# A streaming-encoder block on 8 cores: sums ahead of the shift, x rows behind slabs, one w_ff2 slab earlier, first rows turned by transfers

## The chip, the cores and the metric

The kernel runs on all 8 cores of one Trainium2 chip. Each core computes one batch element by itself; no core talks to another. The time is the device time in microseconds (us) of the slowest core, and lower is better.

## The reference, cut to what matters

One layer over x of 2048 tokens by 1024 channels per core. The parts that matter here, with `h` the normed and modulated rows:

```
mod = silu(c) @ ada_w + ada_b                      # 6 vectors of 1024
h   = rmsnorm(x) * (1 + sc_m) + sh_m
u, q, k, v, g, gates = split(h @ w_in)             # 512 x5, then 2 x 1024
y   = mixer(u: windowed sums 2, 4, 8, 16;  q, k, v, g: chunkwise retention)
x   = x + gt_m * rmsnorm(merged @ w_out)
h   = rmsnorm(x) * (1 + sc_f) + sh_f
x   = x + gt_f * rmsnorm(relu(h @ w_ff1)**2 @ w_ff2)
```

## The kernel before, in words

The kernel is written engine by engine. Each engine runs one list of instructions in program order, and semaphores tie the lists together. `Queue.wait_ge` is a wait on a semaphore, so whatever stands behind a wait on its engine waits as well. Tokens are handled in 16 row tiles of 128 (`NT`) and four blocks of 512 (`NB`). Weights come as slabs, 512 columns of w_in, ada_w, w_out or w_ff1 or 512 rows of w_ff2, 1 MB each once cast to bf16. GpSimd (POOL) issues all slabs, in an order written out by hand in `pool_program`. SyncE (SP) issues all rows: x, the residual, the output and the rows that are turned.

**The start.** SP loads x row tiles (L282); in the kernel before, tiles 0 to 5 go at once, tile 6 waits for the second ada_w slab (`l_a1`), tile 8 for w_u (`l_u`). POOL issues two ada_w slabs and w_u. Per tile, ScalarE squares and sums (`square`, L895), POOL makes the root (L369, L373), VectorE scales into `xnb` (`xn_scale`, L1076), TensorE turns the tile (`x_turn`, L563), and VectorE multiplies it by the modulation into `hT` (`h_scale`, L1119). VectorE's list there is h_scale(0), then h_scale(1), xn_scale(4), h_scale(2), xn_scale(5), and so on. TensorE's list is x_turn(0 to 5), then the wait for `l_u`, then 16 units of w_u (`u_unit`, L576) with x_turn(6 to 15) between them. x_turn(t) waits for h_scale(t - 2). ScalarE squares tile 8 + n behind its copy of unit n.

**Sums, shift and retention.** After the u units TensorE does 16 units with w_g (L588), with two ada_w slabs (L557) and a small product for a bias (L618) between them. VectorE meanwhile does the windowed sums of the four blocks (`pool_start`, L1166 and L1168, and `pool_rest`, L1135 and L1150), adds the shift to blocks of `hT` (`shift`, L1184), and then starts rope (L1218, L1221) of the retention loop. In that loop TensorE projects q, k and v of a tile (L626). The q product of tile 1 waits until VectorE has roped q of tile 0, and rope waits for the sums of all four blocks.

```
for n in range(NB): dc in range(8): gate half_units; b >= 1: w_out(t) after every second dc
ff1(0) with w_out(12..15) between its units; ff2_pair(); ff2(0, 2), ff2(0, 3); ff1(1); ff2(1, .) ...
```

**Gates, w_out and the rows for the second half.** The gate stage is L705 and L720, and w_out is L785. For each row tile t of the mixer's result `y_back(t)` (VectorE, L1354, L1358) makes the new residual, `f_front(t)` (ScalarE, L996) its squares and `f_back(t)` (VectorE, L1381) the normed row in bf16. Rows 4 to 15 are stored to `rows` in HBM (`row_store`, L317) and later read back turned by DMA transposes (`turn_rows`, L330). Rows 0 to 3 are turned on TensorE in block 2 (`early_back`, eight transposes per tile into PSUM bank 6, L563), and evacuated by ScalarE (`h2_evac`, L1004) and VectorE (`evac5`, L1344) into `h2E`. w_out(t) of block 2 waits for that evacuation.

**The feed-forward part.** `ff1(b)` is 32 units of w_ff1 (L828), each with relu on ScalarE (L1037) and a square on VectorE (L1415). In block 0, w_out(12 to 15) stand behind units `YF`, and f_front and f_back of rows 11 to 15 behind units `FF`, which begins with 0. `ff2_pair` (L848) then takes two row tiles through the w_ff2 slabs in the order `W2ORDER`, and `ff2` (L869) the other 14. In POOL's list slabs 4, 1 and 3 of w_ff2 are issued between rows 12 to 15 (L473), and 6, 5 and 7 once the last rows are stored (`rs0`, `rs1`), with 5 also behind w_out's end (`pe_y`) and 7 behind ff1(0).

Of the kernel before, what the change touches and what calls it, by code (L numbers as in the profile page):

```python
# [11 lines left out]
AF = mybir.ActivationFunctionType  # L12
# [5 lines left out]
NT = 16  # L18
# [37 lines left out]
class Queue:  # L56
# [16 lines left out]
    "pe_gate pe_br pe_y pe_h2 pe_f1 "  # L73
    "act_sq act_sin act_u act_g act_qk act_v act_S act_on act_fold act_esc "
    "act_ysq act_relu act_h2 act_fsq "
# [8 lines left out]
def build():  # L84
# [25 lines left out]
    with es:  # L110
# [159 lines left out]
        def row_no(t):  # L270
            return 16 * ((t - 4) // 2 + 1)

        def sp_program(eng):
            q = Queue(eng)
            eng.dma_start(out=cc[:], in_=cc_d).then_inc(sem["cc_l"], 16)
            for t in range(NT):
                if t == 6:
                    q.wait_ge(sem["l_a1"], 16)
                if t >= 8:
                    q.wait_ge(sem["l_u"], 16)  # L280
                    q.wait_ge(sem["dve_xnb"], t - 7)
# [31 lines left out]
            def row_store(t):  # L313
                q.wait_ge(sem["dve_xn"], t + 1)
                if t >= 6:
# [3 lines left out]
            def turn_rows(b):  # L319

                for s_ in range(2):
                    q.wait_ge(sem[f"rs{s_}"], row_no(14 + s_))
                if b < 3:
                    q.wait_ge(sem["pe_y"], NT)
                else:
                    q.wait_ge(sem["pe_f1"], 64)
                if b > 1:
                    q.wait_ge(sem["turned"], 128 * (b - 1))
                for k in range(8):
                    eng.dma_start_transpose(out=h2T[b % 2][:, k, :], in_=row_d[b * 512:(b + 1) * 512, k * 128:(k + 1) * 128]  # L330
                                            ).then_inc(sem["turned"], 16)

            res_load(0, x_d)
            for t in range(NT):
# [3 lines left out]
                if t >= 5:  # L338
                    row_store(t - 1)
            row_store(15)  # L340
            res_load(NT, x1_d)
            for b in range(NB):
                for tl in range(4):
                    n = NT + b * 4 + tl
                    if tl == 0 and b < 3:
                        turn_rows(b + 1)
# [12 lines left out]
        def pool_program(eng):  # L359
# [154 lines left out]
            for tl in range(4):  # L514
                y_power(12 + tl)
                f_power(12 + tl)
# [10 lines left out]
            q.wait_ge(sem["pe_y"], NT)  # L527
            w2_load(5)
# [18 lines left out]
        def pe_program(eng):  # L547
# [241 lines left out]
            def early_back(tl):  # L789

                q.wait_ge(sem["dve_xn"], tl + 1)
                q.wait_ge(sem["dve_ytmp"], 4 + tl)
                transposes(psb(6), ROWS[tl], 8).then_inc(sem["pe_h2"], 1)

            for b in range(NB):
                for dc in range(8):
# [4 lines left out]
                    if b == 2 and dc % 2 == 0:  # L801
                        early_back(dc // 2)
                    if b and dc % 2:
# [82 lines left out]
        def act_program(eng):  # L886
# [113 lines left out]
            def h2_evac(n, bank, dst):  # L1000
                q.wait_ge(sem["pe_h2"], n + 1)
                pv = psb(bank)
                for c in range(3):
                    ins = eng.activation(out=dst(c), in_=pv[:, c * 128:(c + 1) * 128], func=AF.Identity,  # L1004
                                         scale=af[:, c:c + 1], bias=sf[:, c:c + 1])
                ins.then_inc(sem["act_h2"], 1)

            for b in range(NB):
                for dc in range(8):
# [6 lines left out]
                    if b == 2 and dc % 2 == 0:  # L1016
                        tl = dc // 2
                        h2_evac(tl, 6, lambda c: h2E[:, c, tl * 128:(tl + 1) * 128])
# [5 lines left out]
            for b in range(NB):  # L1024
# [4 lines left out]
                if b == 0:  # L1029
                    q.wait_ge(sem["rs0"], row_no(6))  # L1030
                    q.wait_ge(sem["rs1"], row_no(7))
# [23 lines left out]
        def dve_program(eng):  # L1055
# [133 lines left out]
            pool_rest(0)  # L1189
            q.wait_ge(sem["pe_ada"], 4)  # L1190
# [7 lines left out]
            pool_start(1)  # L1198
# [3 lines left out]
            pool_rest(1)  # L1202
            pool_start(2)
# [138 lines left out]
            def evac5(pv, dst, a_t, s_t, name):  # L1342
                for c in range(3, 8):
# [152 lines left out]
```

## Time and profile before

| | |
|---|---|
| runs of the kernel before | 927.97, 928.09, 947.96 us; median 928.09 |
| the profiled execution | 926.38 us |
| its span on the slowest core (core 0) | 924.8 us |
| spans of cores 0 to 7 | 924.8, 917.7, 917.4, 924.3, 919.9, 923.7, 923.6, 918.4 us |
| TensorE matmul busy, core 0 | 854.5 us, 92% of the span |
| VectorE, ScalarE, GpSimd busy | 430.0, 292.7, 165.0 us |
| share of the last chain that is TensorE | 75% |

The span runs from the first to the last instruction of a core. The profiled execution is 1.6 us longer than its span. TensorE's busy time says where it had work, and its waits say where the rest went.

### The profile page before, as it was taken

The page shows a single profiled execution, that of the slowest core. Times are in us where ns is not written, and L with a number is a line of the kernel's source. Part 1 is how long each engine was busy: PE and PEld are TensorE (multiplying, and loading weights), DVE is VectorE, ACT ScalarE, POOL GpSimd, SP SyncE. Part 2 cuts the span into 40 slices and gives each one's busy share as a digit, 9 for nine tenths or more (in the row PEclk, how much of TensorE's full clock was granted, in tenths as well). Part 3 has the DMA queues.
Part 4 walks back from the last instruction along what each step waited for, and adds up shares of the span by engine and source line. Part 5 has one row for each costly group of instructions (what it writes and reads, how often), then busy time and mean ns, then how long its engine had stood idle before and what let it go on. Part 6 is the DMA issues. An engine that isn't in the chain of part 4 may idle for free.

```text
span 924.8 us, 13495 instructions; the slowest of 8 cores (917.4 to 924.8 us)
## 1 busy us (share of the span) xinstructions
PE 854.5 (92%) x4651; PEld 410.4 (44%) x4738; DVE 430.0 (46%) x748; ACT 292.7 (32%) x540; POOL 165.0 (18%) x303
## 2 busy tenths in 40 slices
PE   0589869999899999999899989999999999999996
PEld 0345435555444444444344434444444444444442
DVE  3674977777643555555445303433134322153122
ACT  3351425565622334433334301232003310133101
POOL 3160046666500121111211100000000000000000
PEclk9999979999999999999999999999999999999999
DMA  8999976836595119353299994310124001210021
GB/s 204 170 238 156 126 103 100 120 52 99 80 187 87 71 66 191 129 126 114 69 199 196 191 166 125 106 31 1 46 88 95 1 1 63 75 46 1 2 91 45
DMA packets 65219, 93.81 MB, mean 101 GB/s; under 512 B 15728, under 2 KB 47744, under 8 KB 65152
## 3 DMA queue, kind: packets, MB, share of 16 engines
q0 software_dynamic: 37664, 43.13, 32.9%
q1 hardware_dynamic: 27488, 49.81, 17.2%
q8 instruction: 39, 0.64, 0.3%
q14 instruction: 28, 0.23, 0.1%
HBM read 112.97 MB, written 19.93 MB: 144 GB/s over the span
## 4 chain that ended last, share of the span: by engine, by line
PE 75%; DMA 11%; DVE 7%; issue 3%; ACT 2%; POOL 1%; DVEq 0%; POOLq 0%; ACTq 0%; SPq 0%
PE ps L869 21%; PE ps L828 19%; PE ps L705 12%; PE ps L720 6%; PE ps L626 5%; PE ps L785 5%; DMA w_u<-w_in 4%; DMA w<-w_ff 3%; DMA xs<-x 2%; PE ps L576 2%; PE ps L588 1%; PE ps L563 1%; DMA x1d<-xs 1%; DVE hT L1184 1%; PE ps L557 1%
## 5 line engine op out<-in xcount | busy, mean ns | idle before, releaser
L869 PE MATMUL ps<-w,hidden 128*128 128x512 bf16 x877 | 193.0, 379 | 1.0
L828 PE MATMUL ps<-h2T,w 128*128 128x512 bf16 x753 | 165.5, 379 | 0.8
L869 PEld LDWEIGHTS ps<-w,hidden 128*128 128x128 bf16 x896 | 87.7, 98 | 105.7
L1415 DVE TENSOR_TENSOR hidden<-relu 128x512 bf16<-128x512 f32 x128 | 87.4, 690 | 96.6 <-ACT relu L1037 96.6
L1037 ACT ACTIVATE relu<-ps 128x512 f32<-128x512 f32 x128 | 76.3, 597 | 135.6 <-PE ps L828 121.7
L828 PEld LDWEIGHTS ps<-h2T,w 128*128 128x128 bf16 x768 | 75.1, 98 | 90.6 <-issue 0.5
L990 ACT ACTIVATE junk<-ps 128x1024 bf16<-128x1024 f32 x31 | 31.7, 1024 | 252.2 <-PE ps L869 166.6
L369 POOL TENSOR_SCALAR stat<-stat 128x1 f32<-128x1 f32 x47 | 13.1, 278 | 551.4 <-ACT junk L990 484.2
L1354 DVE SCALAR_TENSOR_TENSOR tmp<-ps,stat,coef_f 128x1024 f32<-128x1024 f32 x15 | 19.3, 1284 | 178.2 <-POOL stat L373 178.1
L963 ACT ACTIVATE esc<-ps,cc 128x512 f32<-128x512 f32 x64 | 43.9, 687 | 84.7 <-PE ps L705 84.6
L705 PE MATMUL ps<-hT,gate 128*128 128x512 bf16 x247 | 59.5, 379 | 1.6 <-DVE esc L1280 1.1
L705 PE MATMUL ps<-hT,gate_sg 128*128 128x512 bf16 x249 | 59.9, 379 | 0.4
L1280 DVE TENSOR_TENSOR esc<-esc,ps 128x512 f32<-128x512 f32 x64 | 42.7, 683 | 35.2 <-PE ps L720 34.4
L828 PE MATMUL ps<-h2T_early,w 128*128 128x512 bf16 x250 | 56.2, 379 | 3.0 <-ACT relu L1037 2.7
L785 PE MATMUL ps<-wo,mergedT 128*128 128x512 bf16 x252 | 57.7, 379 | 0.2
L1354 DVE SCALAR_TENSOR_TENSOR tmp<-ps,stat,coef_m 128x1024 f32<-128x1024 f32 x16 | 20.5, 1284 | 69.5 <-POOL stat L373 69.5
L1358 DVE TENSOR_TENSOR xs<-xs,tmp 128x1024 f32<-128x1024 f32 x31 | 38.0, 1225 | 6.4 <-DVE tmp L1354 5.6
L626 PE MATMUL ps<-w_q,hT 128*128 128x512 bf16 x127 | 31.7, 393 | 9.1 <-DVE mq L1221 8.9
L828 PEld LDWEIGHTS ps<-h2T_early,w 128*128 128x128 bf16 x256 | 24.8, 98 | 33.6 <-issue 4.7
L785 PEld LDWEIGHTS ps<-wo,mergedT 128*128 128x128 bf16 x256 | 25.0, 98 | 30.2 <-issue 0.2
L705 PEld LDWEIGHTS ps<-hT,gate_sg 128*128 128x128 bf16 x256 | 25.0, 98 | 29.7
L705 PEld LDWEIGHTS ps<-hT,gate 128*128 128x128 bf16 x256 | 24.8, 98 | 30.2 <-issue 1.3
(168 smaller groups left out, 990.6 us busy)
## 6 DMA issues: line engine op xcount, KB each, us to landing
w<-w_ff POOLq DMA_DIRECT2D x16, 1024.0 KB, 25.4
xr<-x SPq DMA_DIRECT2D x16, 512.0 KB, 10.4
xs<-x SPq DMA_DIRECT2D x16, 512.0 KB, 3.7
x1d<-xs SPq DMA_DIRECT2D x16, 512.0 KB, 5.4
xs<-x1d SPq DMA_DIRECT2D x16, 512.0 KB, 3.2
out<-xs SPq DMA_DIRECT2D x15, 512.0 KB, 2.6
adaP<-ada_w POOLq DMA_DIRECT2D x4, 1024.0 KB, 20.5
w_u<-ada_w POOLq DMA_DIRECT2D x3, 1024.0 KB, 10.8
```

The costliest lines, as they stand in the source:

```text
L626: ins = eng.matmul(ps[:, bank, :], lhsT=hT[:, t // 4, k, (t % 4) * 128:(t % 4 + 1) * 128], rhs=w_[:, k, :], start=k == 0, stop=k == 7)
L705: ins = eng.matmul(ps[:, gb, :], lhsT=gates_w[g][a_][:, k, off:off + 128], rhs=hT[:, b, k, :], start=k == 0, stop=k == 7)
L720: ins = eng.matmul(ps[:, rb, :], lhsT=w_[:, j * 2 + a_, off:off + 128], rhs=src[:, b, j, :], start=j == 0, stop=j == 3)
L785: ins = eng.matmul(ps[:, yb + half, :], lhsT=mergedT[:, b % 2, c, tl * 128:(tl + 1) * 128], rhs=wo_slab[half][:, c, :], start=c == 0, stop ...
L828: ins = eng.matmul(ps[:, 4 + f % 2, :], lhsT=w1[s_][:, k, fo:fo + 128], rhs=h_t[:, k, :], start=k == 0, stop=k == 7)
L869: ins = eng.matmul(ps[:, yb + half, :], lhsT=hidden[:, f, tl * 128:(tl + 1) * 128], rhs=w2[s_][:, f % 4, half * 512:(half + 1) * 512], sta ...
L963: eng.activation(out=esc[m % 4][:], in_=ps[:, BANKS[PAIR[m]][0], :], func=AF.Sigmoid, bias=cc[:, CC_BG + g * 8 + dc:CC_BG + g * 8 + dc + 1 ...
L1037: eng.activation(out=relu_sc[min(b, 1)][f % 2][:], in_=ps[:, 4 + f % 2, :], func=AF.Relu).then_inc(sem["act_relu"], 1)
L1280: eng.tensor_tensor(out=esc[m % 4][:], in0=esc[m % 4][:], in1=ps[:, BANKS[PAIR[m]][1], :], op=ALU.mult).then_inc(sem["dve_e"], 1)
L1354: eng.scalar_tensor_tensor(out=tmp[:], in0=ps2(bank), scalar=stat[:, c0 + 2:c0 + 3], in1=coef[:], op0=ALU.mult, op1=ALU.mult).then_inc(sem ...
L1358: eng.tensor_tensor(out=xs[n % 2][:], in0=xs[n % 2][:], in1=tmp[:], op=ALU.add).then_inc(sem["dve_y"], 1)
L1415: eng.tensor_tensor(out=hidden[:, f, :], in0=relu_sc[min(b, 1)][f % 2][:], in1=relu_sc[min(b, 1)][f % 2][:], op=ALU.mult).then_inc(sem["dv ...
```

## The change

Seven edits.

1. VectorE: the sums of block 1 (`pool_start(1)`, `pool_rest(1)`) move ahead of the wait for the two ada_w slabs, and `pool_start(2)` takes the old place of `pool_start(1)`.
2. SP: x tile 2 and what follows waits for the first ada_w slab (`l_a0`), x tile 4 and what follows for w_u (`l_u`).
3. Rows 0 to 3 are stored and turned by DMA transposes too: SP stores row t - 1 from t = 1, and issues two of the eight transposes of block 0 in each of t = 5 to 8.
4. `early_back`, `h2_evac` and `evac5` go, on TensorE, ScalarE and VectorE, with w_out's wait. VectorE scales the turned block 0 in block 3 instead, four slices at dc = 4 and four at dc = 6 (L1404 before is the same operation).
5. All rows use the four buffers `xnE`; ff1(0) waits for that scaling.
6. `FF` begins with 2 instead of 0.
7. w_ff2's slab 5 is issued behind y_power(15) and w_out's end, ahead of f_power(15); `W2ORDER` takes 5 ahead of 6.

```diff
-        ROWS = [xn[t % 2] if 4 <= t < 8 else xnE[t % 4] for t in range(NT)]
-        W2ORDER = (0, 2, 4, 1, 3, 6, 5, 7)
+        ROWS = [xnE[t % 4] for t in range(NT)]
+        W2ORDER = (0, 2, 4, 1, 3, 5, 6, 7)
-        FF = (0, 7, 13, 19, 25)
+        FF = (2, 7, 13, 19, 25)
...
             for t in range(NT):
-                if t == 6:
-                    q.wait_ge(sem["l_a1"], 16)
+                if t == 2:
+                    q.wait_ge(sem["l_a0"], 16)
+                if t == 4:
+                    q.wait_ge(sem["l_u"], 16)
                 if t >= 8:
-                    q.wait_ge(sem["l_u"], 16)
                     q.wait_ge(sem["dve_xnb"], t - 7)
...
+                if b and k == 0:
+                    q.wait_ge(sem["turned"], 128 * b)
+                eng.dma_start_transpose(out=(h2T[b % 2] if b else h2E)[:, k, :],
+                                        in_=row_d[b * 512:(b + 1) * 512, k * 128:(k + 1) * 128]).then_inc(sem["turned"], 16)
...
                 res_store(t, x1_d)
-                if t >= 5:
+                if t >= 1:
                     row_store(t - 1)
+                if 5 <= t < 9:
+                    turn_rows(0, 2 * (t - 5))
+                    turn_rows(0, 2 * (t - 5) + 1)
...
             for tl in range(4):
                 y_power(12 + tl)
+                if tl == 3:
+                    q.wait_ge(sem["pe_y"], NT)
+                    w2_load(5)
                 f_power(12 + tl)
...
             w2_load(6)
-            q.wait_ge(sem["pe_y"], NT)
-            w2_load(5)
...
-            def early_back(tl):
-
-                q.wait_ge(sem["dve_xn"], tl + 1)
-                q.wait_ge(sem["dve_ytmp"], 4 + tl)
-                transposes(psb(6), ROWS[tl], 8).then_inc(sem["pe_h2"], 1)
...
-                        if b == 2:
-                            q.wait_ge(sem["dve_h2"], dc // 2 + 1)
                         w_out(t, 6)
...
-                q.wait_ge(sem["dve_h2"], b + 4)
+                q.wait_ge(sem["dve_h2"], b + 1)
...
             pool_start(0)
             pool_rest(0)
+            pool_start(1)
+            pool_rest(1)
             q.wait_ge(sem["pe_ada"], 4)
...
-            pool_start(1)
+            pool_start(2)
             q.wait_ge(sem["pe_gb"], 1)
...
-            pool_rest(1)
-            pool_start(2)
             pool_rest(2)
             shift(0)
...
-                if 6 <= t < 8:
-                    q.wait_ge(sem[f"rs{t % 2}"], row_no(t - 2))
-                elif 8 <= t < 12:
-                    q.wait_ge(sem["pe_h2"], t - 7)
-                elif t >= 12:
+                if t >= 4:
                     q.wait_ge(sem[f"rs{t % 2}"], row_no(t - 4))
...
+                    if b == 3 and dc in (4, 6):
+                        scale_rows(0, (0, 4) if dc == 4 else (4, 8))
```

## Rows read from the trace of the kernel before

**Rows 1.** TensorE's waits: releaser, us in total, times, longest.
```profile
PE ps L626 <- DVE mq L1221: 8.9, 1, 8.9
PE ps L848 <- DMA w<-w_ff: 4.4, 3, 2.1
PE ps L828 <- ACT relu L1037: 2.7, 2, 2.4
```
**Rows 2.** Stretches of core 0: us, PE busy (count), PEclk, DMA share, GB/s.
```profile
109.00:130.00 21.00, 11.86 (x51) 0.76 0.58 81
...
525.00:558.00 33.00, 28.50 (x130) 1.00 1.17 159
```
**Rows 3.** The same view, core 1, one stretch.
```profile
525.00:558.00 33.00, 33.00 (x154) 1.00 0.83 154
```
**Rows 4.** Timeline 86 to 130: start, us, engine, instruction, [idle before <- releaser].
```profile
86.26 0.23 DVE L1060 COPY modsb<-ps 128x4 f32<-128x4 f32 x2 [8.07 <-PE ps L557]
...
92.24 0.16 DVE L1200 COPY gb<-ps 128x4 f32<-128x4 f32 x1 [2.83 <-PE ps L618]
...
98.20 0.68 DVE L1166 TENSOR_TENSOR pooledT<-ua 128x512 bf16<-128x512 f32 x1
...
98.80 1.79 DVE L1168 TENSOR_TENSOR treeA<-ua 128x1578 f32<-128x1578 f32 x1
...
112.33 1.89 PE L626 MATMUL ps<-w_v,hT 128*128 128x512 bf16 x8
...
121.73 0.68 DVE L1218 TENSOR_TENSOR mq<-ps,cos_t 128x512 f32<-128x512 f32 x1
...
123.15 1.87 PE L626 MATMUL ps<-w_q,hT 128*128 128x512 bf16 x4 [8.93 <-DVE mq L1221]
...
129.84 0.39 PE L646 MATMUL ps<-qkT 128*128 128x128 bf16 x4
```
**Rows 5.** Timeline 346 to 347, TensorE: the first early_back and what follows.
```profile
346.08 0.61 PE L563 MATMUL ps<-cb,xnE 128*128 128x128 bf16 x8
...
346.53 1.89 PE L705 MATMUL ps<-hT,gate 128*128 128x512 bf16 x8
```
**Rows 6.** Timeline at ff1(0)'s start.
```profile
458.89 1.06 ACT L996 ACTIVATE junk<-xs 128x1024 bf16<-128x1024 f32 x1 [3.11 <-DVE xs L1358]
...
460.93 3.61 PE L828 MATMUL ps<-h2T_early,w 128*128 128x512 bf16 x16 [2.39 <-ACT relu L1037]
```
**Rows 7.** DMA issues at 526 to 530: count, KB each, median us to landing.
```profile
w<-w_ff POOLq DMA_DIRECT2D x3, 1024.0 KB, 20.7
```
**Rows 8.** DMA issues of the page, w_u alone.
```profile
w_u<-w_in POOLq DMA_DIRECT2D x1, 1024.0 KB, 36.3
```
**Rows 9.** Stretch 24 to 31: PE, PEld, DVE, ACT, POOL busy, PEclk, DMA, GB/s.
```profile
24.00:31.00 7.00, 1.23 (x47) 1.18 (x45) 3.69 (x5) 3.24 (x5) 1.47 (x4) 1.00 1.15 169
```
**Rows 10.** The chain that ended last: start, us, what; x tile 8 and an h_scale.
```profile
39.97 4.84 DMA xr<-x
47.98 1.23 DVE hT L1119
```
**Rows 11.** Timeline, first u unit, VectorE's scaling of tile 8, TensorE's turn of it.
```profile
40.36 3.19 PE L576 MATMUL ps<-hT,w_u 128*128 128x512 bf16 x7 [0.64 <-DMA w_u<-w_in]
...
47.31 0.75 DVE L1076 TENSOR_SCALAR xnb<-xr,srs 128x1024 bf16<-128x1024 f32 x1 [2.42 <-POOL srs L373]
...
49.34 0.61 PE L563 MATMUL ps<-cb,xnb 128*128 128x128 bf16 x8 [1.39 <-DVE hT L1119]
```
**Rows 12.** DMA transposes, all 24: issue ns min/median/max, first and last start; landing.
```profile
L330 SPq DMA_TRANSPOSE h2T<-rows x24: 1161/1262/9918, 526.9 to 711.4; - x24
...
DMA to landing us min/median/max: 2.6/3.5/23.0
```
**Rows 13.** Timeline, SP's store of row 7 and VectorE's f_back of row 9.
```profile
417.80 0.39 SPq L317 DMA_DIRECT2D rows<-xn  x1
...
433.75 0.75 DVE L1381 TENSOR_SCALAR xnE<-xs,stat 128x1024 bf16<-128x1024 f32 x1 [0.92 <-POOL stat L373]
```

More of the change, by code:

```diff
@@ L270, in row_no @@
         def row_no(t):
-            return 16 * ((t - 4) // 2 + 1)
+            return 16 * (t // 2 + 1)
         def sp_program(eng):
@@ L345, in sp_program @@
                     if tl == 0 and b < 3:
-                        turn_rows(b + 1)
+                        for k in range(8):
+                            turn_rows(b + 1, k)
                     if n + 1 < 2 * NT:
@@ L800, in pe_program @@
                             half_unit(m + g)
-                    if b == 2 and dc % 2 == 0:
-                        early_back(dc // 2)
                     if b and dc % 2:
@@ L998, in f_front @@
                 q.wait_ge(sem["act_fsq"], t + 1)
[L1000 to L1006, printed above, removed]
             for b in range(NB):
@@ L1340, in dve_program @@
             eng.tensor_copy(out=crow[:], in_=ps[0:8, 6, 0:256]).then_inc(sem["dve_crow"], 1)
-            def evac5(pv, dst, a_t, s_t, name):
-                for c in range(3, 8):
-                    ins = eng.tensor_scalar(out=dst(c), in0=pv[:, c * 128:(c + 1) * 128], scalar1=a_t[:, c:c + 1],
-                                            scalar2=s_t[:, c:c + 1], op0=ALU.mult, op1=ALU.add)
-                ins.then_inc(sem[name], 1)
             def y_back(n, bank, coef, name):
@@ L1382, in f_back, with scale_rows @@
                                   op0=ALU.mult).then_inc(sem["dve_xn"], 1)
+            def scale_rows(b, part=(0, 8)):
+                h_t = h2T[b % 2] if b else h2E
+                q.wait_ge(sem["turned"], 128 * b + 128)
+                for k in range(*part):
+                    ins = eng.tensor_scalar(out=h_t[:, k, :], in0=h_t[:, k, :], scalar1=af[:, k:k + 1],
+                                            scalar2=sf[:, k:k + 1], op0=ALU.mult, op1=ALU.add)
+                if part[1] == 8:
+                    ins.then_inc(sem["dve_h2"], 1)
             for b in range(NB):
@@ L1392, in dve_program @@
                         f_back(b * 4 - 5 + dc // 2)
-                    if b == 2 and dc % 2 == 0:
-                        tl = dc // 2
-                        q.wait_ge(sem["act_h2"], tl + 1)
-                        evac5(psb(6), lambda c: h2E[:, c, tl * 128:(tl + 1) * 128], af, sf, "dve_h2")
+                    if b == 3 and dc in (4, 6):
+                        scale_rows(0, (0, 4) if dc == 4 else (4, 8))
                     if b and dc % 2:
@@ L1399, in dve_program @@
                         y_back(t, 6, coef_m, "coef0")
-            def scale_rows(b):
-                q.wait_ge(sem["turned"], 128 * b)
-                for k in range(8):
-                    ins = eng.tensor_scalar(out=h2T[b % 2][:, k, :], in0=h2T[b % 2][:, k, :], scalar1=af[:, k:k + 1],
-                                            scalar2=sf[:, k:k + 1], op0=ALU.mult, op1=ALU.add)
-                ins.then_inc(sem["dve_h2"], 1)
             for b in range(NB):
```

25 lines of the change are left out of this document (7 added, 18 removed).

## Prediction

> **What bounds the kernel now.** I read the spans of the cores first, then the page's busy shares and chain, then TensorE's waits, then the timeline around each wait, and last the DMA issues. TensorE is busy 92% of the span and is three quarters of the last chain, so what counts is where it stands still or runs slowly. Outside the start, three waits are long enough to matter [rows 1]: 8.9 us for VectorE's rope, 4.4 us for slabs of w_ff2, 2.7 us for a relu. The first also costs clock. In the 21 us around it the granted clock averages 0.76 [rows 2], which is (1 - 0.76) x 2 x 21 = 10.1 us at 1.2 GHz instead of 2.4 GHz: eight matmuls take 1.89 us before the wait and four take 1.87 us behind it [rows 4]. The second wait is there on some cores only. In the same stretch core 1 is busy for the whole 33.0 us, core 0 for 28.50, with a DMA share of 0.83 against 1.17 [rows 2, 3]. Core 0 is one of four that end near 924 us, the other four end near 918. The metric is the slowest core, so I sum for core 0.
>
> **Sums of block 1 ahead of the shift.** VectorE stands idle for 8.07 us until the ada_w product is done, and for 2.83 us before the bias copy [rows 4]. A block's sums cost 2.39 us for the first part (98.20 to 98.80 + 1.79) and 5.9 us for the rest (end of the bias copy, 92.3, to 98.20): 8.25 us. Now block 1 fills the 8.07 us with 0.2 us over, and block 2's first part fills the place in front of the bias copy as block 1's did. Nothing is added or removed, but behind the copy one block less stands ahead of rope: rope's first operation moves from 121.73 to 113.5 and the q product of tile 1 from 123.15 to 114.9. TensorE's own three projections of tile 0 end at 112.33 + 1.89 = 114.2, so some 0.7 us of wait is left, and the limit after that is TensorE. The gain is 8.25 us.
>
> With 0.7 us of wait instead of 8.9 I expect no fall of the clock. From 123.15 to the scores of tile 0 at 129.84 [rows 4] stand 16 projections, 8 small turns and a wait for k's rope. If all 16 ran at half rate for want of clock, that is 16 x (0.47 - 0.24) = 3.7 us, by 1.87 us for four and 1.89 for eight. At least nothing is gained, if k's rope sets the pace. I take the middle of 0 and 3.7, lowered to 1.7 us because rope of k and POOL's addition behind it must come in between. Sum of this edit: 10.0 us, bounds 8.25 and 12.
>
> **First rows turned by transfers.** TensorE loses four early_backs. One costs 0.45 us (346.08 to 346.53), since the gate matmuls follow it without a gap [rows 5]: 1.8 us. The evacuations that go (12 on ScalarE, 20 on VectorE) lay beside TensorE, as do the eight scalings that come: each is at most the 0.75 us of an f_back, which has twice the columns [rows 13], and VectorE is 46% busy. SP gets four row stores and eight transposes on the queue that also carries the residual's loads. At the median issue of 1.26 us a pair takes 2.5 us and lands 3.5 us later [rows 12]. The last pair can go at about 418.2, behind the store of row 7, and the first scaling comes behind f_back of row 9 at 434.5 [rows 13]. 418.2 + 2.5 + 3.5 = 424.2 leaves 10 us. So I count these at nothing; without that cover VectorE stops in its list, TensorE's banks aren't freed, and every us of it is a us of the end.
>
> The Trainium skill's "Advanced Engine Details and Errata", section X-Bar Transpose (TRN2), says that transpose DMAs are as fast as regular ones. By the rows the median transpose is quick to land, but one issue took 9.9 us and one landing 23 us [rows 12]; by the page the margin would be as I count it and the slower rival below would have no chance, by the rows it keeps a small one.
>
> **f_front(11) two units later.** The relu of unit 1 stands behind f_front(11), which waits 3.11 us for the residual, and TensorE waits 2.39 us for it [rows 6]. With relus 1 and 2 ahead of it, the residual is there when ScalarE gets to it. VectorE's f_back(11) moves two units too, which holds back x loads by about a us; they wait for stores anyway. I take 2.4 us, bounds 0 (the wait comes back two units on, or at a later row whose x load is late) and 2.7 [rows 1].
>
> **Slab 5 of w_ff2 earlier.** Three slabs are issued together at about 527 to 530 and land 20.7 us later in the median [rows 7]. One is now issued at w_out's end, some 17 us sooner, and only two are behind the stores. But TensorE comes to them 2.4 us sooner too, by the edit before, and core 0's DMA is full (share 1.17) [rows 2], so the same bytes have to pass. Only what the early slab moves in otherwise slack DMA time is gained. Bounds: 0, and the 4.5 us between core 0 and core 1 (33.0 - 28.50) [rows 2, 3]. I take 2.5 us, a little over the middle, since the late slabs on core 0 are late by only a few us.
>
> **x rows behind slabs.** This edit works against the start. w_u lands at 3.5 + 36.3 = 39.8 [rows 8], TensorE's first u unit starts at 40.36 [rows 11]. Without x in flight the DMA wrote 169 GB/s [rows 9]: a slab of 1.05 MB takes 6.2 us, and as it reads twice that in f32 (338 GB/s), an x tile of 0.52 MB, read once, takes 1.55 us. Four tiles (4 to 7) no longer run ahead of w_u, so it lands 4 x 1.55 = 6.2 us sooner, at 33.6. The other bound: three slabs are 18.6 us, and if all of the other 21.2 us were the eight tiles, one would be 2.65 us and w_u would land at 29.2. I take 33, near the first.
> But x_turn(4) and (5) stand in TensorE's list ahead of the wait for w_u, and their tiles are only issued once w_u has landed. Tile 8 shows that path: 4.84 us to landing (39.97 to 44.81) [rows 10], xnb from 47.31 for 0.75 us [rows 11], that is 8.1 us from issue. Then VectorE's list puts h_scale(2), xn_scale(5), h_scale(3): 1.2 + 0.75 + 1.2 [rows 10, 11], and x_turn(5), eight turns at the low clock, about 1 us, with some 0.2 us for semaphores. The first u unit starts 12.5 us behind w_u's landing: 45.5, 5.1 us later than now. TensorE's wait of 1.39 us for tile 8 [rows 11] goes, since rows flow ahead of it. Loss 3.7 us. With w_u at 29.2 it is 0 (41.7 - 40.4 - 1.4), with 33.6 and no wait regained 5.7.
>
> **The sum.** -10.0 - 1.8 - 2.4 - 2.5 + 3.7 = -13.0 us. Against the profiled execution's 926.4 us that is 913.4. The median of the runs lies 1.7 us above that execution, so I forecast 914.0 us. The bounds added up give 926.4 - 8.25 - 1.8 + 5.7 = 922 and 926.4 - 12 - 1.8 - 2.7 - 4.5 = 905.4. A measurement of this kernel tells about 2%, 18.6 us, from no change, so the forecast is within it, on the fast side.
>
> **Rivals.**
> - *The start costs nothing and slab 5 gives all.* w_u lands near 29 and all of the 4.5 us goes. For it: eight tiles and three slabs don't fill 39.8 us at the rates above (18.6 + 12.4 = 31.0), so what fills the rest may shrink too. Against: the first slab can't start earlier. 914.0 - 3.7 - 2.0 = 908.3.
> - *The DMA sets the time up to the last w_ff2 slab.* The bytes ahead of it are the same, so it lands when it did, and neither the relu's 2.4 us nor the slab's 2.5 shows. For it: the share of 1.17 on core 0. Against: core 1's 0.83 in the same stretch. 914.0 + 4.9 = 918.9.
> - *Slower: the transposes hold up VectorE in block 3.* Should each of the eight take the longest issue, 9.9 us [rows 12], the last pair is issued by 418.2 + 19.8 = 438.0 and lands at 461, 26.5 us behind the 434.5 at which VectorE wants them. TensorE stops with it: 914.0 + 26.5 = 940.5. It makes the kernel slower than 928.1 once the landing comes 14 us behind 434.5, at 448.6. Against: that issue was taken beside three slabs in flight; here one w_ff1 slab at most is.
> - *The sums' edit does not do what it says,* because rope then waits for something else. Only the clock's 1.7 us and half of the 8.25 would come: 914.0 + 5.8 = 919.8. Against: everything else that rope and the q product need is there by 114.2.
>
> **How the numbers follow.** Chances: forecast 0.55, start and slab 0.2, DMA 0.14, sums 0.06, transposes 0.05. The range takes in the bounds of the sum and the three middle rivals and leaves out most of the last: 906 to 922. Faster by over 2% is below 909.5: the first rival, most of it, and the forecast's own tail: 0.2. Slower by over 2% needs the transposes near their worst: 0.03. The rest, 0.77, is within 2%.
>
> **What would show it.** VectorE's 8.07 us ahead of the modulation's copy are gone, the q product of tile 1 starts some 8 us earlier relative to the end of the g units, and the granted clock around it is 1.0. The first u unit starts near 45.5, and the last one ends 3 to 4 us later than at 77.7. No L563 from `xnE` stands in block 2, and the scalings in block 3 show no wait. The relu wait of 2.39 us is gone, and the L848 waits on the slowest core are 1 to 3 us. The forecast is wrong if the first u unit starts by 42, if the clock still falls behind g, or if a DMA wait stands before the scaling.

## The result and the profile after

The changed kernel takes 916.15 us (median of four runs, 915.67 to 917.48). Its ratio to the kernel before is 0.9874, 95% interval 0.9851 to 0.9898, or 11.7 us of 928. Its profiled execution took 915.67 us. Runs in which the cores of a die ran at a lower granted clock, and some per cent longer, are left out of every time and ratio from here on. The forecast was 914.0 with a range of 906 to 922: the time lies in the range and on the right side, and 2.1 us of the gain are missing.

The cores of the changed kernel, from the view of the cores:

```profile
core 0: 913.6 us, clock 0.998
core 1: 909.6 us, clock 0.998
core 2: 914.1 us, clock 0.996
core 3: 908.6 us, clock 0.998
```

Before, four cores ended near 924 us and four near 918. Now the spread is 5.5 us, and core 2 is the slowest. TensorE's waits there, and below them one wait of core 0 in the kernel before:

```profile
PE ps L568 <- DVE xnb L1057: 18.8, 2, 13.1
PE ps L568 <- DVE hT L1100: 15.9, 6, 6.2
PE ps L843 <- DMA w<-w_ff: 3.3, 2, 2.1
PE ps L631 <- DVE mq L1202: 0.6, 1, 0.6
```

```profile
PE ps L563 <- DVE hT L1119: 6.5, 6, 2.4
```

Of the three waits of [rows 1], rope's 8.9 us is 0.6, the relu's is gone, and the slabs' is still 3.3. The waits for `hT` ahead of the turns in the start have grown from 6.5 to 15.9 us. From the first and last instructions of each stage, core 0 of before beside core 2 of after (the slowest of each):

| stage | before, us | after, us | difference |
|---|---|---|---|
| first u unit starts at | 40.4 | 45.3 | +4.9 |
| first q product at | 108.9 | 112.6 | +3.7 |
| retention's projections, length | 129.2 | 119.1 | -10.1 |
| gates to the start of ff1(0) | 215.1 | 213.3 | -1.8 |
| ff1(0) | 72.2 | 69.1 | -3.1 |
| ff2_pair | 32.5 | 32.9 | +0.4 |
| the rest of the feed-forward part | 358.9 | 359.1 | +0.2 |

The first row lies inside the second. From the second on, the differences add up to -10.7 us, as between the spans (924.8 and 914.1).

**Sums.** VectorE's timeline, core 2 (start, us, instruction, idle before it):

```profile
90.22 0.22 DVE L1041 COPY modsb<-ps 128x4 f32<-128x4 f32 x2
...
95.99 0.16 DVE L1183 COPY gb<-ps 128x4 f32<-128x4 f32 x1 [2.62 <-PE ps L623]
```

The copy that stood behind 8.07 us of idling [rows 4] now has no idle time before it; block 1's sums fill the hole. On TensorE's timeline the q product of tile 1 comes at once:

```profile
118.55 1.89 PE L631 MATMUL ps<-w_q,hT 128*128 128x512 bf16 x8 [0.59 <-DVE mq L1202]
120.27 0.39 PE L568 MATMUL ps<-cb,qrot 128*128 128x128 bf16 x4
```

Eight matmuls take 1.89 us here; before, four took 1.87. The same 21 us of the two stages, and the pair's stretch, from the view of stretches (us, PE busy and count, PEld, DVE, ACT, POOL, granted clock, DMA share, GB/s):

```profile
112.60:133.60 21.00, 19.59 (x123) 9.89 (x122) 16.60 (x43) 8.30 (x20) 12.45 (x19) 1.00 0.88 127
514.00:547.00 33.00, 29.68 (x130) 12.80 (x128) 0.73 (x2) 1.71 (x3) 1.80 (x4) 0.95 1.10 175
```

The clock of 0.76 [rows 2] is 1.00 in the first. In the second, core 2 is busy for 29.7 us of 33, the DMA share is 1.10, and the clock is 0.95.

**Slabs.** Core 2's timeline around `ff2_pair`:

```profile
501.00 0.81 POOL L477 DMA_DIRECT2D w<-w_ff  x1
...
519.49 1.56 POOL L477 DMA_DIRECT2D w<-w_ff  x2 [12.32 <-DMA rows<-xnE]
...
536.15 3.61 PE L843 MATMUL ps<-w,hidden 128*128 128x512 bf16 x16 [1.22 <-DMA w<-w_ff]
541.87 5.30 PE L843 MATMUL ps<-w,hidden 128*128 128x512 bf16 x16 [2.10 <-DMA w<-w_ff]
```

Slab 5 goes out at 501.0, 18.5 us ahead of the other two, and is no longer waited for; 6 and 7 still are. Every core now spends 29.8 to 32.9 us in the pair, where one without a wait takes 27.6. Before, it was 27.6 to 33.0, and four cores had 28.3 or less. The mean of the eight went from 30.0 to 30.8. Core 0 of the kernel before, through the same slabs:

```profile
543.36 3.61 PE L848 MATMUL ps<-w,hidden 128*128 128x512 bf16 x15 [0.51 <-DMA w<-w_ff]
549.09 3.61 PE L848 MATMUL ps<-w,hidden 128*128 128x512 bf16 x16 [2.12 <-DMA w<-w_ff]
554.46 3.61 PE L848 MATMUL ps<-w,hidden 128*128 128x512 bf16 x16 [1.76 <-DMA w<-w_ff]
```

It waits 4.4 us, and core 2 of the changed kernel 3.3. But behind its last wait core 2's sixteen matmuls take 5.30 us instead of 3.61, at the lower clock, so its pair is no shorter.

**Start.** First a row of the DMA issues of the first 6 us, then core 2's timeline from x tile 4 on:

```profile
w_u<-w_in POOLq DMA_DIRECT2D x1, 1024.0 KB, 29.1
```

```profile
37.32 1.06 ACT L890 ACTIVATE junk<-xr 128x1024 bf16<-128x1024 f32 x1 [5.30 <-DMA xr<-x]
...
41.71 1.01 PE L568 MATMUL ps<-cb,xnb 128*128 128x128 bf16 x8 [6.20 <-DVE hT L1100]
...
44.47 1.01 PE L568 MATMUL ps<-cb,xnb 128*128 128x128 bf16 x8 [1.75 <-DVE hT L1100]
...
45.27 2.19 PE L581 MATMUL ps<-hT,w_u 128*128 128x512 bf16 x5
```

w_u, issued at 3.5, lands at 32.6 instead of 39.8 [rows 8], but TensorE waits for `x_turn(4)` and `x_turn(5)`, whose tiles were only issued behind it. The first u unit starts at 45.3 instead of 40.36 [rows 11].

**Turned rows.** The transposes of block 0 and VectorE's scaling of them, from the line's view and the timeline:

```profile
L330 SPq DMA_TRANSPOSE h2T_early<-rows x8: 1247/1448/3773, 368.3 to 411.6; - x8
```

```profile
425.54 0.75 DVE L1352 TENSOR_SCALAR xnE<-xs,stat 128x1024 bf16<-128x1024 f32 x1 [0.92 <-POOL stat L377]
426.21 1.37 DVE L1359 TENSOR_SCALAR h2T_early<-h2T_early,af,sf 128x512 bf16<-128x512 bf16 x4
```

The last is issued at 411.6, and the scaling at 426.2 has no idle time before it.

### The profile page after: what moved, and what is told of

The parts are those of the page before. It is cut to its first block, busy times and chain, and to the rows that moved or that the text cites. A ratio compares the mean times of both kernels' runs of the same rounds, so it can differ in the third digit from the quotient of the medians.

```text
span 914.1 us, 13501 instructions; the slowest of 8 cores (908.6 to 914.1 us)
## 1 busy us (share of the span) xinstructions
PE 855.5 (94%) x4706; PEld 408.3 (45%) x4706; DVE 427.5 (47%) x736; ACT 288.3 (32%) x528; POOL 162.8 (18%) x303
## 3 DMA queue, kind: packets, MB, share of 16 engines
q0 software_dynamic: 37664, 43.13, 32.9%
## 4 chain that ended last, share of the span: by engine, by line
PE 80%; DMA 7%; DVE 6%; issue 2%; ACT 2%; POOL 2%; DVEq 0%; POOLq 0%; ACTq 0%; SPq 0%
PE ps L823 23%; PE ps L864 21%; PE ps L710 12%; PE ps L790 6%; PE ps L725 6%; PE ps L631 5%; DMA w_u<-w_in 3%; DMA w<-w_ff 2%; PE ps L581 2%; PE ps L593 1%; DMA rows<-xnE 1%; PE ps L568 1%; DVE hT L1165 1%; PE ps L562 1%; DMA xr<-x 1%
## 5 line engine op out<-in xcount | busy, mean ns | idle before, releaser
L1261 DVE TENSOR_TENSOR esc<-esc,ps 128x512 f32<-128x512 f32 x64 | 42.7, 683 | 36.4 <-PE ps L725 35.5
L568 PE MATMUL ps<-cb,xnb 128*128 128x128 bf16 x128 | 12.1, 252 | 35.0 <-DVE xnb L1057 18.8
L710 PEld LDWEIGHTS ps<-hT,gate_sg 128*128 128x128 bf16 x256 | 25.1, 98 | 30.2
L790 PEld LDWEIGHTS ps<-wo,mergedT 128*128 128x128 bf16 x256 | 25.1, 98 | 30.2
L823 PEld LDWEIGHTS ps<-h2T_early,w 128*128 128x128 bf16 x256 | 25.0, 98 | 30.2 <-issue 0.9
## 6 DMA issues: line engine op xcount, KB each, us to landing
xr<-x SPq DMA_DIRECT2D x16, 512.0 KB, 10.5
```

Source lines behind the costliest of these rows:

```text
L710: ins = eng.matmul(ps[:, gb, :], lhsT=gates_w[g][a_][:, k, off:off + 128], rhs=hT[:, b, k, :], start=k == 0, stop=k == 7)
L790: ins = eng.matmul(ps[:, yb + half, :], lhsT=mergedT[:, b % 2, c, tl * 128:(tl + 1) * 128], rhs=wo_slab[half][:, c, :], start=c == 0, stop ...
L823: ins = eng.matmul(ps[:, 4 + f % 2, :], lhsT=w1[s_][:, k, fo:fo + 128], rhs=h_t[:, k, :], start=k == 0, stop=k == 7)
L1261: eng.tensor_tensor(out=esc[m % 4][:], in0=esc[m % 4][:], in1=ps[:, BANKS[PAIR[m]][1], :], op=ALU.mult).then_inc(sem["dve_e"], 1)
```

## The experiments

Each time is a median of three to ten runs, on the same chip as runs of the kernel before, whose medians were 927.1 to 928.4 us. Kernels of different chips are best compared by their ratios, given with their 95% intervals. The interval of the changed kernel is 0.9851 to 0.9898, so a difference of 1 to 2 us from it (experiments 2, 3 and 5) isn't shown by the times alone. There the lengths of the stages on eight cores carry the argument. "Pair" is the length of `ff2_pair`.

**1. The sums where they were.** The changed kernel with VectorE's order as before.

```diff
-            pool_start(1)
-            pool_rest(1)
             q.wait_ge(sem["pe_ada"], 4)
...
-            pool_start(2)
+            pool_start(1)
             q.wait_ge(sem["pe_gb"], 1)
...
+            pool_rest(1)
+            pool_start(2)
             pool_rest(2)
```

> The changed kernel with the sums of block 1 back behind the two ada_w slabs. Theory A: from the first q product to the last of the projections 129 us instead of 119.1, the granted clock around 115 to 135 falls to 0.76 to 0.84 again, and the time rises by 10 us to 926. Theory B, most of it came from another edit: it rises by less than 6 us.

It took 926.63 us, ratio 0.9993 [0.998, 1.0005]: 10.5 us more than the changed kernel, as theory A said. The wait of 8.9 us is back, retention takes 127.7 to 129.3 us on the eight cores against 119.0, and eight q products behind the wait take 3.57 us instead of 1.89:

```profile
124.00 3.57 PE L631 MATMUL ps<-w_q,hT 128*128 128x512 bf16 x8 [8.93 <-DVE mq L1202]
```

The same edit alone on the kernel before, the reverse of that diff:

> The kernel before with the sums' edit alone. Undone in the changed kernel this edit was worth 10.5 us. Theory A (what waits for w_ff2's slabs is set by the DMA, so part of every gain ahead of them is lost there): the retention stretch falls by 10 us to 118 to 119, the pair of ff2 grows from a mean of 30.0 us to 31.5 or more, and the time falls by 8 to 9.5 us only, to 918 to 920. Theory B (the parts add up): the whole 10.3 us, about 917.5, with a mean pair of 30.

918.76 us beside 928.38, ratio 0.99 [0.988, 0.9921]. The 9.6 us lie between the two theories, and the interval covers both. Retention fell to 119.1 in the mean, but the mean pair is 30.3, not the 31.5 of theory A. Four cores have the pair that theory A said, 31.5 us or more, the slowest one 34.9, and the other four 27.6 to 29.0. Still, nearly all of the sums' gain reaches the end.

**2. The x loads' waits as before.**

```diff
-                if t == 2:
-                    q.wait_ge(sem["l_a0"], 16)
-                if t == 4:
-                    q.wait_ge(sem["l_u"], 16)
+                if t == 6:
+                    q.wait_ge(sem["l_a1"], 16)
                 if t >= 8:
+                    q.wait_ge(sem["l_u"], 16)
```

> The changed kernel with the x rows' waits put back as before (tile 6 behind the second ada_w slab, tile 8 behind w_u). Theory A, the waits cost 3.7 us through x_turn(4) and x_turn(5) in TensorE's list: the first u unit starts at 40.4 instead of 45.3, the last one at 77 instead of 81, and the time falls by 3 to 4.5 us, to about 912.5 (ratio to the kernel before about 0.9835). Theory B, the late start is given back before the end of the g units or by slabs that land later: first unit at 40.4, but a time within 1 us of 916.

914.39 us, ratio 0.9862 [0.9848, 0.9877]: 1.8 us less by the medians, 1.1 by the ratios, and less than theory A wanted by either. u units start at 39.1 to 41.0 again, and the mean first q product is at 109.0 instead of 111.9, 2.9 us earlier. But the mean pair grew from 30.8 to 32.1. So the edit did delay the stages, and part of the delay is given back in the pair.

**3. The wait for w_u ahead of tile 6.**

```diff
-                if t == 4:
+                if t == 6:
                     q.wait_ge(sem["l_u"], 16)
```

> The changed kernel with the wait for w_u put before x tile 6 instead of 4 (tiles 2 to 5 behind the first ada_w slab). Theory A, it is x_turn(4) and x_turn(5) ahead of the first u unit that cost: w_u lands at 32.6 + 2 x 1.55 = 35.7, the first u unit starts by 36.5, and then TensorE waits 4 to 5 us ahead of x_turn(6), so that the u units end within 1.5 us of the kernel before (77.3) and the time is near 913.5. Theory B, the order in the lists is not what matters but that tiles come late at all: the first u unit starts later than 40.

914.06 us, ratio 0.9855 [0.9838, 0.9872]. w_u, issued at 3.5, lands 32.1 us later instead of 29.1, at 35.6: 1.5 us for each of the two tiles now ahead of it, as the prediction priced them. The first u unit starts at 38.14 (37.3 to 40.2 on the eight cores, where theory A wanted 36.5). It still stands behind the turn of tile 5, which now ends sooner, and the wait moves to the turn behind the unit, held up by the later tiles:

```profile
37.34 1.01 PE L568 MATMUL ps<-cb,xnb 128*128 128x128 bf16 x8 [0.78 <-DVE hT L1100]
38.14 3.21 PE L581 MATMUL ps<-hT,w_u 128*128 128x512 bf16 x8
45.23 1.01 PE L568 MATMUL ps<-cb,xnb 128*128 128x128 bf16 x8 [3.88 <-DVE hT L1100]
```

So it was the two turns ahead of the wait for `l_u` in TensorE's list, and not w_u, that held the first u unit at 45.3: here w_u lands later and the unit starts 7 us sooner. The latest of the eight cores ends its u units at 80.6 instead of 82.4; in the mean they end 1.5 us later than in the kernel before, at the edge of theory A.

**4. Slab 5 where it was.**

```diff
-        W2ORDER = (0, 2, 4, 1, 3, 5, 6, 7)
+        W2ORDER = (0, 2, 4, 1, 3, 6, 5, 7)
...
-                if tl == 3:
-                    q.wait_ge(sem["pe_y"], NT)
-                    w2_load(5)
...
             w2_load(6)
+            q.wait_ge(sem["pe_y"], NT)
+            w2_load(5)
```

> The changed kernel with w_ff2's slab 5 issued behind slab 6 again, in the old order of use. Theory A, the DMA is full up to the last slab and an early slab only trades places: ff2_pair's stretch stays at 30 to 34 us on the slowest core, row 15's store lands some 3 us sooner (7 us instead of 10), and the time is within 1.5 us of 916. Theory B, the early slab does gain the 2.5 us that were forecast: the stretch grows by 2.5 to 5 us, and so does the time.

919.39 us, ratio 0.9913 [0.9898, 0.9928]: 3.2 us more than the changed kernel, so theory A missed. Theory B has the time, but not the stretch: the mean pair is 31.5 against 30.8. The slowest core, 6, has a pair of 35.0, and it also waited 2.1 us for a w_ff1 slab, so the profile doesn't put all of the 3.2 us on slab 5. Slab 5's edit alone on the kernel before:

> The kernel before with slab 5 of w_ff2 earlier and used earlier, and nothing else. Undone in the changed kernel it cost 3.2 us. Theory A, it gains about that wherever the w_ff2 slabs are late: the slowest cores' ff2_pair falls from 31 to 33 to 28 to 30 us, and the time by 2 to 4 us to about 924.5. Theory B, it only pays once the relu wait is gone: 927 to 928.

925.76 us beside 927.80, ratio 0.9979 [0.9963, 0.9994]: 2.0 us, at theory A's lower end. The mean pair falls from 30.0 to 28.8, but one core still takes 33.5.

**5. f_front(11) ahead of relu 1.**

```diff
-        FF = (2, 7, 13, 19, 25)
+        FF = (0, 7, 13, 19, 25)
```

> The changed kernel with f_front(11) and f_back(11) back behind unit 0. Theory A: TensorE's relu wait of 2.4 us is back near the third unit and ff1(0) takes 2.4 to 3.1 us longer; as the w_ff2 slabs are late by about that, the waits for them get shorter by as much on the slow cores and the time rises by 0 to 2 us only. Theory B, the two are independent: the time rises by the whole 2.4 to 3.1 us.

917.17 us, ratio 0.9897 [0.988, 0.9913]: 1.0 us more. ff1(0) takes 71.3 us on six cores and 73.0 on two, against 69.1, and the mean pair falls to 28.8, as theory A said. The same edit of FF, on top of the sums' edit on the kernel before:

> The kernel before with the sums' edit and FF's edit. Theory A: FF's edit shortens ff1(0) by 2.2 to 3 us and the pair takes back half or more, so it is worth 0 to 1.5 us over sums_alone. Theory B: it is worth 2.4 us.

917.77 us, ratio 0.9894 [0.9873, 0.9916], where the sums' edit alone has 918.76 and 0.99: 1.0 us by the medians, 0.6 by the ratios. ff1(0) falls from a mean of 72.8 to 69.1, and the mean pair rises from 30.3 to 32.6: 2.3 of the 3.7 us are given back. Core 4, the slowest, now waits three times:

```profile
532.68 5.30 PE L848 MATMUL ps<-w,hidden 128*128 128x512 bf16 x15 [2.28 <-DMA w<-w_ff]
540.38 3.61 PE L848 MATMUL ps<-w,hidden 128*128 128x512 bf16 x16 [2.39 <-DMA w<-w_ff]
545.88 3.61 PE L848 MATMUL ps<-w,hidden 128*128 128x512 bf16 x16 [1.89 <-DMA w<-w_ff]
```

**6. The transposes of block 1 behind slab 7.** They share the DMA with slabs 6 and 7 in the changed kernel, issued at 519.0.

```diff
-                    if tl == 0 and b < 3:
+                    if tl == 0 and 0 < b < 3:
                         for k in range(8):
                             turn_rows(b + 1, k)
                     if n + 1 < 2 * NT:
                         res_load(n + 1, x1_d)
+                    if tl == 0 and b == 0:
+                        q.wait_ge(sem["w2_7"], 16)
+                        for k in range(8):
+                            turn_rows(1, k)
```

> The changed kernel with the eight transposes of block 1 held back until w_ff2's slab 7 has landed, and the second residual load put ahead of them. Theory A, the DMA is full up to the last w_ff2 slab and these transposes are part of what fills it: slabs 6 and 7 land 4 to 8 us sooner, ff2_pair takes 27.6 to 28.5 us on every core instead of 29.8 to 32.9, and the time falls by 3 to 5 us, to about 912. Theory B, the slabs are late because of each other and of HBM: the stretch stays at 30 to 33 us and the time within 1 us of 916. The transposes land later, but ff1(1) needs them only some 28 us behind ff2_pair, so in neither theory does it wait.

916.02 us, ratio 0.9872 [0.9855, 0.9889]: no difference, as in theory B. The mean pair is 30.9. The transposes alone didn't make the slabs late. Together with the x loads' old waits:

> The same with the x rows' waits put back as before the change as well. Putting them back alone gave 914.4, only 1.8 us of the 3.7 by which the u units ended sooner, and ff2_pair became longer (29 to 34 us). Theory A, the rest was lost to w_ff2 slabs: with the transposes out of their way all of it shows, ff2_pair takes 27.6 to 28.5 us, and the time is 3.7 us under that of the run with late transposes alone, about 908.5. Theory B, it was lost in the start of single cores: the two together give no more than 1.8 us over late transposes alone.

913.35 us, ratio 0.9849 [0.9832, 0.9866]: 2.7 us under late transposes alone, between the two theories, and with a mean pair of 31.0 against theory A's 27.6 to 28.5. And with the wait for w_u ahead of tile 6:

> The changed kernel with the wait for w_u ahead of x row 6 instead of 4, and the transposes of block 1 held until slab 7 of w_ff2 has landed. The parts alone gave 914.06 and 916.02 against 916.15. Theory A (the late slabs are a matter of DMA bytes, so holding the transposes gives at most some tenths): 913.5 to 914.1. Theory B (each gives its own share): 913.0 or less.

912.88 us, beside 927.08 of the kernel before; ratio 0.9844 [0.9828, 0.9861]. It is the lowest ratio of the kernels that leave nothing out. The number is in theory B's range, but the interval covers that of experiment 3, so that the transposes add anything isn't shown.

**7. Half of two slabs.** Slabs 6 and 7 of w_ff2 are loaded with half their bytes, and ff2 multiplies the loaded half twice: TensorE's work is the same, 1.05 MB of writes are left out.

```diff
-                eng.dma_start(out=w2[i][:], in_=wff2_d[i * 512:(i + 1) * 512, :].rearrange("(c p) n -> p c n", p=128)
+                nc_ = 2 if i > 5 else 4
+                eng.dma_start(out=w2[i][:, :nc_, :],
+                              in_=wff2_d[i * 512:i * 512 + nc_ * 128, :].rearrange("(c p) n -> p c n", p=128)
...
-                                                 rhs=w2[s_][:, f % 4, half * 512:(half + 1) * 512],
+                                                 rhs=w2[s_][:, f % (2 if s_ > 5 else 4), half * 512:(half + 1) * 512],
```

> The changed kernel, but the last two slabs of w_ff2 (6 and 7) are loaded with half their bytes, and ff2 multiplies by the loaded half twice: work is left out of the transfers (1.05 MB of DMA writes less in this stretch), none of TensorE's. Theory A (the bytes that the DMA has to move set when these slabs land): the pair of ff2 lasts 27.6 to 28.5 us on every core instead of 29.8 to 32.9, the stretch of ff1(0) stays 69.1, and the time falls from 916.1 to about 912 (the cores that start the pair last, at 515.4, are then the slowest). Theory B (they are late by when they are issued and a fixed latency): the pair still lasts 30 us or more on most cores and the time is 915 to 916.

912.73 us beside 927.08, ratio 0.984 [0.9826, 0.9855]: 3.2 us less than the changed kernel by the ratios. The pair takes 27.6 or 27.7 us on seven cores and 30.2 on one. So a fixed delay behind the issue isn't what makes these slabs late: issued at the same moment with half the bytes, they are in time on seven cores. An earlier issue helps as well, as slab 5 shows, which is no longer waited for. Core 5, the slowest, through the stretch:

```profile
520.00:544.00 24.00, 24.00 (x113) 10.88 (x112) 0.00 (x0) 1.11 (x2) 1.53 (x3) 1.00 0.97 139
```

With the slabs out of the way, the two disputed edits were undone once more, x first, then FF:

> As w2_half, with the waits of the x loads as before the change. The whole x loads' edit cost 1.8 us with full slabs (916.15 against 914.39), though the last u unit ended about 3 us sooner without it. Theory A (the rest was hidden because slabs were waited for anyway): with the waits for slabs gone, undoing the x edit shows 2.5 to 3.5 us, so about 909. Theory B (the spread between cores eats it): again under 2 us, so 910.5 or more, with a pair of 27.6 on every core.

909.72 us, 3.0 us under w2_half, on the same chip; the mean pair is 27.8. The first q product is 3.6 us earlier in the mean, so most of the x edit's price shows once the slabs are nearly out of the way. Its slowest core, 0, still waits 1.5 us for a w_ff1 slab and 1.5 us for a w_ff2 slab.

> As w2_half, with f_front(11) back ahead of relu 1. With full slabs this cost 1.1 us of the 2.2 that TensorE waits for the relu. Theory A (the other half was given back to slabs that are late anyway): with half slabs it costs the whole 2.2, so 2.0 to 2.5 us more than w2_half. Theory B (the relu's wait overlaps something else): about 1 us more than w2_half.

915.59 us, 2.9 us over w2_half, where it was 1.0 with full slabs. The expected 2.0 to 2.5 is passed by the cores that lose clock behind the wait (below): ff1(0) takes 71.3 us on six cores and 73.0 on two, one of them the slowest. The kernel before with half slabs:

> The kernel before with slabs 6 and 7 of w_ff2 loaded with half their bytes and their loaded half multiplied twice: work is left out of the transfers. Theory A: the pair lasts 27.6 to 28 on all cores, as in the changed kernel with half slabs (912.73), and the time falls to 922 to 924; the distance between the two kernels is then 10 to 11 us instead of 11.8, and made of the sums, the early rows, the relu and the x rows alone. Theory B (in the kernel before the slabs are late by their issue, not by their bytes): the pair stays above 30 on some cores, and the time above 925.

922.91 us, ratio 0.9944 [0.9927, 0.9961], pair 27.6 or 27.7 on all cores. The slabs' waits were thus worth 5.2 us before, by the ratio. The changed kernel on the same chip:

> The changed kernel once more, on the chip of these runs, for comparison with them: 915.2 to 917.0, ratio 0.986 to 0.989.

917.26 us, ratio 0.9885 [0.9865, 0.9905]: the ratio is as expected, the time slightly above.

## Why the prediction was right and where it was wrong

**Where it was wrong: f_front(11) and slab 5, -2.4 and -2.5.** These two terms were to show 4.9 us in ff1(0) and the pair. In the slowest cores they show 3.1 - 0.4 = 2.7. The term that failed is slab 5's: the pair was to be 2.5 us shorter and is 0.4 longer on the slowest core, 0.7 longer in the mean. On the slowest core the waits for slabs did fall, from 4.4 to 3.3 us, but the lower clock behind the last one took 1.7 us, and the sum had no term for that. In the mean of eight the waits themselves grew, from 1.8 to 2.7 us. The terms were worked out one beside the other, as if what is gained ahead of the slabs were kept. The text did say that TensorE "comes to them 2.4 us sooner too" and that the DMA is full, and counted it at nothing in the sum. The runs price it. With full slabs the relu's edit is worth 1.0 us by the medians, both on the kernel before with the sums' edit and in the changed kernel, and 2.9 when half of two slabs is left out. Slab 5's own term was sized well where it stands alone: 2.5 foreseen, 2.0 measured in the kernel before and 3.2 in the changed one. But it is used up in paying for the slabs' lateness that the other edits bring: the mean pair is 28.8 with slab 5's edit alone, 32.6 with the sums' and the relu's and no slab edit, and 30.8 with all.

The rival that "the DMA sets the time up to the last w_ff2 slab" (918.9, chance 0.14) named part of the mechanism. Experiment 7 shows it: less to transfer, and the waits go, in both kernels. As a forecast it was too strong, for it gave the slab edit nothing. Nor does the last slab land "when it did": TensorE could go on with it at 554.46 on core 0 before and at 541.87 on core 2 now. That is 12.6 us sooner, and the stages ahead of ff1(0) account for 8.2 of them. The other 4.4 are near the 4.9 of the two terms, and the clock took 1.7 of them back. What it had against it, a share of 0.83 on core 1 [rows 3], was the share of a core that waited for no slab; it said nothing of what that core would do if TensorE came 3 us sooner, and in the changed kernel no core is free of the wait.

As a check on the other terms, take the kernels with half slabs, where the slabs' part is out of the sum: -10.0 - 1.8 - 2.4 + 3.7 = -10.5 us foreseen, and 922.91 - 912.73 = 10.2 measured (by the two ratios 9.7, since the two were measured on different chips). That the sum fits is partly luck: on the slowest cores of the two profiles retention gives 8.7 us, ff1(0) 4.2, and the first q product comes 4.4 us later.

**Sums, -10.0.** Right in place and size: -10.1 in the retention's length on the slowest cores and -9.4 in the mean of eight, 10.5 by undoing, 9.6 alone. The remaining wait of 0.7 us is 0.6, and the granted clock is 1.00. The middle value for the clock, 1.7, came out with the rest of the term; it was a choice between bounds and no more.

**Early rows, -1.8.** The stretch from the last projection to ff1(0) is 1.8 us shorter, on all eight cores. The scaling waits for nothing, so the slower rival fell. What the four stores and eight transposes cost elsewhere wasn't tried by itself.

**x rows behind slabs, +3.7.** The mechanism and its times were right: w_u at 32.6 for 33 foreseen, the first u unit at 45.3 for 45.5, no more wait of 1.39 us, the first q product 3.7 us later. Experiment 3 shows that the two turns in TensorE's list are the reason. The size in the end is smaller: 1.8 us by undoing with full slabs (1.1 by the ratios), 3.0 with half. Delay ahead of a transfer that is late anyway is partly free, for the same reason that gain there is partly lost. Two errors of one kind and opposite sign, this one and the relu's, hid a part of each other: that is luck, and the total of the sum is nearer than its terms. The sum fits one core of each neighbouring pair; the others start their u units some 3.5 us sooner (below). The metric asks for the later ones.

**Two readings of the prediction.** It put its own gain within the 2% that a measurement can't tell from no change. The interval of the ratio is a quarter of a per cent to either side, so the gain of 1.3% is plainly a gain. And in the rival on the sums, 5.8 us is what would still come (1.7 and half of 8.25), and 4.2 what would be missing: its time is 918.2, not 919.8. The range holds either.

**What stays open.** The parts undone one at a time add up to 10.5 + 1.8 + 1.0 + 3.2 - 1.8 = 14.7 us (1.8 for the early rows by the stage's length), and the whole is 11 to 12. Some of it is that the slabs' wait is shared by several edits, and some that the slowest core is the worst of eight draws. How much is either isn't settled. Nor is it why one of two neighbouring cores gets its w_u first.

## What to carry to other kernels

A gain ahead of a transfer that already lands late can be partly lost in a longer wait for it. It depends on where the gain lies: the sums' 10 us, gained ahead of all issues of w_ff1 and w_ff2, came through nearly whole, and of the relu's 3.7 us in ff1(0), gained while these slabs are on their way, 2.3 came back in the pair. Test it by leaving half of the bytes out, which costs one run and tells whether a fixed delay or the transfer is the limit. When several edits lie ahead of one late landing, sum the arrivals first and the wait once, not each edit's wait. And when loads are put behind one another, look through the consumer's list for what stands ahead of the wait that you shorten: two turns of later tiles took back all that w_u's earlier landing had given.

## What was not expected of the hardware

**One wait, two prices.** In the kernel before, all cores wait 2.4 us for the relu at ff1(0)'s start. Core 4's timeline has, behind the wait,

```profile
459.16 5.30 PE L828 MATMUL ps<-h2T_early,w 128*128 128x512 bf16 x16 [2.38 <-ACT relu L1037]
464.30 3.62 PE L785 MATMUL ps<-wo,mergedT 128*128 128x512 bf16 x16
```

where core 0's sixteen matmuls behind the same wait take 3.61 us [rows 6]. The 1.7 us are the clock: over 452 to 470 the granted clock is 0.91 on cores 4 and 7, and 1.00 on the six others. ff1(0) takes 73.3 us on those two and 71.6 to 72.2 elsewhere. Core 2 of the changed kernel pays the same 1.7 us in the pair (5.30 us at 541.87), so of its 5.3 us over the 27.6, 3.3 are waiting and 1.7 clock. On core 3, whose pair is 29.8, the clock stays at 1.00:

```profile
511.60:541.40 29.80, 27.90 (x129) 12.39 (x128) 0.69 (x1) 1.71 (x3) 1.71 (x3) 1.00 1.14 160
```

The Trainium skill ("TensorE: Matmul & The Clock Gate", section What's actually happening) says that the chip's judgment of TensorE's activity runs free of the kernel's own start. That two cores with the same wait come out differently agrees with it. For a sum it means that a wait near this size has a price of 2.4 or 4.1 us. How many cores draw the larger one differs: ff1(0) takes 73.3 us on two cores here, on four with slab 5's edit alone, and on five both with the sums' edit alone and with half slabs. The slowest core of the changed kernel drew it in the pair, and so did that of the sums' and relu's edits alone (core 4, 5.30 us at 532.68); the slowest core of the kernel before did not.

**One late core in each pair.** Before, the u units start at 39.4 to 40.5 on all cores. In the changed kernel they start at 46.5 and 42.7 on cores 0 and 1, 45.3 and 42.6 on 2 and 3, 45.8 and 42.4 on 4 and 5, 46.0 and 42.0 on 6 and 7. In its second profile the late ones are 1, 3, 4 and 6 (45.1 to 46.1), the others at 42.1 to 42.7. So it is no property of a core. The landings tell the two apart: the core whose w_u lands first is the early one. On cores 0 and 1 (w_u from the DMA issues, then SP's next x rows, then ScalarE's start on tile 5, the second x row issued behind w_u):

```profile
w_u<-w_in POOLq DMA_DIRECT2D x1, 1024.0 KB, 29.4
32.94 3.38 SPq L283 DMA_DIRECT2D xr<-x  x6
40.86 1.06 ACT L890 ACTIVATE junk<-xr 128x1024 bf16<-128x1024 f32 x1 [1.52 <-DMA xr<-x]
```

```profile
w_u<-w_in POOLq DMA_DIRECT2D x1, 1024.0 KB, 28.5
32.08 3.80 SPq L283 DMA_DIRECT2D xr<-x  x8
37.01 1.06 ACT L890 ACTIVATE junk<-xr 128x1024 bf16<-128x1024 f32 x1
```

A lead of 0.9 us at w_u has become 3.8 at tile 5, as at the first u unit. In the eight profiles with these waits of the x rows, that is 32 pairs of neighbours, the one with the earlier w_u starts its u units first in 30. In the other two (cores 6 and 7 with slab 5 where it was, and with late transposes) w_u lands at the same time on both, and they start within 0.2 us of each other. The Trainium skill ("HBM Reference", section Specifications (TRN2)) says that two cores share the bandwidth of one memory domain. That the rows of the first core then take from what is left for the second would fit; no run here was made to test it.

**Transposes beside slabs.** Eight transposes of block 1 take 23.9 us to issue while slabs 6 and 7 are in flight, and 10.8 when they are held until slab 7 has landed (core 2 of each):

```profile
519.02 23.88 SPq L330 DMA_TRANSPOSE h2T<-rows  x8
```

```profile
542.08 10.79 SPq L330 DMA_TRANSPOSE h2T<-rows  x8
```

The Trainium skill's page weighed in the prediction ("Advanced Engine Details and Errata", section X-Bar Transpose (TRN2)) says that transposes are as fast as regular transfers. For block 0 the margin that was counted held: the median issue takes 1.4 us, the longest 3.8. Beside the two slabs the issue is more than twice as long as behind them. The kernel's time is the same with either.
